# Layer 1's second feed-forward: three pairs on x ahead of its norm, the other 38 units in passes of 512 columns on the normed x

**Profile.** The page is one execution under the profiler, slowest core; times in us unless marked ns, Lnnn a source line. Parts: engine busy times, 40 slices in busy tenths (PEclk is TensorE's granted clock), DMA queues, the critical chain, the costliest instruction groups (busy, mean ns, idle before and its releaser), DMA issues.

```text
span 2373.1 us, 36500 instructions
## 1 busy us (share of the span) xinstructions
PE 2353.3 (99%) x14394; PEld 2041.6 (86%) x14394; DVE 1532.6 (65%) x2603; ACT 1016.6 (43%) x1702; POOL 406.0 (17%) x427
## 2 busy tenths in 40 slices
PE   9999999999999999999999999999999999999998
PEld 6888889777888888988888978999989999999887
DVE  5888765784698865523323586666677665667874
ACT  5222224654522223422223465555456444446663
POOL 2221221240222131111011131121000220000110
PEclk9999999999999999999999999999999999999999
DMA  9566542212366754222332222555534555434553
GB/s 354 195 212 205 183 158 90 64 58 91 120 215 237 245 209 168 92 96 97 98 98 98 80 93 82 187 180 186 170 116 136 176 173 175 154 122 157 191 189 133
DMA packets 97865, 360.76 MB, mean 152 GB/s; under 512 B 11024, under 2 KB 11792, under 8 KB 96544
## 3 DMA queue, kind: packets, MB, share of 16 engines
q1 hardware_dynamic: 75744, 272.84, 34.3%
q0 software_dynamic: 21952, 85.59, 10.1%
HBM read 357.34 MB, written 1.05 MB: 151 GB/s over the span
## 4 chain that ended last, share of the span: by engine, by line
PE 95%; DVE 2%; ACT 1%; issue 1%; DMA 1%; POOL 0%; DVEq 0%; ACTq 0%; POOLq 0%
PE bank L815 26%; PE bank L817 26%; PE bank L816 26%; PE bank L822 6%; PE bank L823 3%; PE bank L1169 1%; PE bank L1139 1%; PE bank L1157 1%; PE bank L1191 1%; DMA arena<-w_mod_first_dram 1%; PE bank L1118 0%; PE bank L1078 0%; ACT ring_high L1396 0%; PE bank L1345 0%; PE bank L1356 0%
## 5 line engine op out<-in xcount | busy, mean ns | idle before, releaser
L1924 DVE TENSOR_TENSOR ring_low<-ring,ring_high 128x1024 fp32r<-128x1024 f32 x520 | 640.1, 1231 | 483.2 <-ACT ring_high L1396 481.0
L815 PE MATMUL bank<-x_parts,ring_high 128*128 128x512 f32 (+2 forms) x2308 | 799.1, 346 | 2.3 <-POOL x_parts L636 1.4
L1396 ACT ACTIVATE ring_high<-ring 128x1024 fp32r<-128x1024 f32 x520 | 547.9, 1054 | 577.1 <-PE bank L817 532.9
L817 PE MATMUL bank<-x_parts,ring_low 128*128 128x512 f32 (+2 forms) x2308 | 786.3, 341 | 0.0
L816 PE MATMUL bank<-x_parts,ring_high 128*128 128x512 f32 (+2 forms) x2308 | 784.9, 340 | 0.0
L815 PEld LDWEIGHTS bank<-x_parts,ring_high 128*128 128x128 f32 x2308 | 434.6, 188 | 68.1 <-issue 13.2
L816 PEld LDWEIGHTS bank<-x_parts,ring_high 128*128 128x128 f32 x2308 | 435.1, 189 | 47.1 <-issue 1.0
L817 PEld LDWEIGHTS bank<-x_parts,ring_low 128*128 128x128 f32 x2308 | 434.6, 188 | 47.3
L646 POOL TENSOR_TENSOR hidden_parts<-fresh,hidden_parts 128x512 fp32r<-128x512 f32 (+2 forms) x132 | 203.6, 1542 | 1006.6 <-ACT hidden_parts L1529 1006.6
L1937 DVE CUSTOM_DVE_ANT_0 mod_products<-mod_ring,csilu 128x1024 bf16<-128x1024 f32 x224 | 303.1, 1388 | 32.4 <-DMA mod_ring<-w_mod_dram 31.4
L815 PE MATMUL bank<-hidden_parts,ring_high 128*128 128x512 f32 (+2 forms) x814 | 280.9, 345 | 0.1
(11 more groups left out here) (268 smaller groups left out, 2757.7 us busy)
## 6 DMA issues: line engine op xcount, KB each, us to landing
ring<-stream_dram SPq DMA_DIRECT2D x517, 512.0 KB, 3.3
mod_ring<-w_mod_dram POOLq DMA_DIRECT2D x128, 512.0 KB, 4.5
arena<-w_mod_first_dram POOLq DMA_DIRECT2D x8, 1024.0 KB, 11.9
ring<-stream_dram POOLq DMA_DIRECT2D x3, 512.0 KB, 10.5
arena<-na_bias_dram POOLq DMA_DIRECT2D x2, 768.0 KB, 11.9
mod_ring<-consts_dram POOLq DMA_DIRECT2D x1, 1076.0 KB, 5.2
resid<-x_dram POOLq DMA_DIRECT2D x2, 512.0 KB, 5.8
resid<-ctx_dram POOLq DMA_DIRECT2D x2, 512.0 KB, 7.0
```

The costliest lines, as they stand in the source:

```text
L815: pe.matmul(out, w[0][:, b], xh, start=start, stop=False)
L817: return pe.matmul(out, w[1][:, b], xh, start=False, stop=stop)
L1396: act.activation(high[:, i % SPLIT], ring[:, u % LOADED], ACT.Copy).then_inc(high_parts, 1)
L1924: dve.tensor_tensor(low[:, u % LOADED], ring[:, u % LOADED], high_f[:, i % SPLIT], ALU.subtract).then_inc(low_parts, 1)
```

**Starting point.**

| | before |
|---|---|
| median of three runs | 2375.81 us (2375.69 to 2375.95) |
| span of the profiled execution | 2373.1 us |
| TensorE busy | 2353.3 us (99%) |
| VectorE busy | 1532.6 us (65%) |
| ScalarE busy | 1016.6 us (43%) |
| GpSimd busy | 406.0 us (17%) |
| gate and up units of the stage | 1501.8 to 1629 us |

**Computes.**

```python
def modulate(h, shift, scale):
    return h * (1.0 + scale) + shift

def swiglu(h, w1, w3, w2):
    return (jax.nn.silu(h @ w1) * (h @ w3)) @ w2

# layer l of the first block, its last step for x:
x = x + mx[5] * (mix_x @ w_out[l])
x = x + 0.5 * mx[8] * swiglu(modulate(rms_norm(x), mx[6], mx[7]), ffn2_w1[l], ffn2_w3[l], ffn2_w2[l])
```

**Change tried.** The stage keeps `early_parts` for its first three pairs (6 units, `EARLY_PAIRS`). Meanwhile VectorE scales x by the modulation and the norm's factor into a free half of `x_parts` (`later_norm`), ScalarE adds the shift and makes the high part (`later_high`, and for odd chunks also the shifted x itself), and the low parts are subtracted by VectorE (even chunks) and GpSimd (odd chunks, `later_low`). The chunks go in three lots, `LATER`: 0 to 2 ahead of pair 0's work on these engines, 3 to 5 ahead of pair 1's, 6 and 7 ahead of pair 2's. From pair 3 on, TensorE takes the other 38 units by `wide_product` on the normed x, after a wait for all eight low parts. ScalarE then copies the second half of each bank out, VectorE adds the halves; no scaling and no shift are needed for these.

```diff
+EARLY_PAIRS = 3
+LATER = [range(0, 3), range(3, 6), range(6, 8)]
...
+        def wide_units(tag, f=0):
+            return tag == ("ffn", 1) or tag == ("ffn2", 1) and f >= EARLY_PAIRS
+        def later_parts():
+            hi, lo = x_parts(N1)
+            place = xf[:, 0:2 * KC * N1].rearrange("p (k c n) -> p k c n", k=2, c=KC)[:, 0, :, NX:N1]
+            return hi[:, :, 0:NX], lo[:, :, 0:NX], place
@@ GpSimd @@
+            def later_low(f):
+                hi, lo, place = later_parts()
+                for c in LATER[f]:
+                    if c % 2:
+                        pool.wait_ge(*when("shifted", ("ffn2", 1), c, "later"))
+                        pool.tensor_tensor(lo[:, c], place[:, c], hi[:, c].bitcast(F32), ALU.subtract).then_inc(
+                            *made("x_low_pool", ("ffn2", 1), c, "later"))
@@ GpSimd, hidden_low @@
                     for f in range(nf):
+                        if tag == ("ffn2", 1) and f < len(LATER):
+                            later_low(f)
                         pool.wait_ge(*when("hidden_high", tag, h, f))
@@ TensorE, ffn @@
+                        if tag == ("ffn2", 1) and f == EARLY_PAIRS:
+                            xh, xl, _ = later_parts()
+                            for c in range(KC):
+                                pe.wait_ge(*when("x_low", ("ffn2", 1), c, "later"))
+                            cols = NX
@@ ScalarE @@
+            def later_high(f):
+                hi, _, place = later_parts()
+                for c in LATER[f]:
+                    shift = mod[:, 1, 0, 6 * KC + c:6 * KC + c + 1]
+                    act.wait_ge(*when("scaled", ("ffn2", 1), c, "later"))
+                    act.activation(hi[:, c], place[:, c], ACT.Identity, bias=shift).then_inc(*made("x_high", ("ffn2", 1), c, "later"))
+                    if c % 2:
+                        act.activation(place[:, c], place[:, c], ACT.Identity, bias=shift).then_inc(
+                            *made("shifted", ("ffn2", 1), c, "later"))
@@ ScalarE, ffn @@
                         if f < nf:
+                            if tag == ("ffn2", 1) and f < len(LATER):
+                                later_high(f)
+                            if wide_units(tag, f):
                                 half_out(tag, "gate", f)
                                 split_ahead(1)
-                            if tag in SCALED_LATE:
+                            if tag == ("ffn2", 1) and wide_units(tag, f):
+                                act.wait_ge(*when("halves_added", tag, "gate", f))
+                                act.wait_ge(*when("hidden", tag, h, f - 2))
+                                act.activation(act_out[:, f % 2, 0:n], squares[:, f % 2, 0:NX], ACT.Silu).then_inc(
+                                    *made("silu", tag, h, f))
+                            elif tag in SCALED_LATE:
@@ VectorE @@
+            def later_norm(f):
+                hi, lo, place = later_parts()
+                for c in LATER[f]:
+                    dve.scalar_tensor_tensor(place[:, c], resid[:, c, META:META + NX],
+                                             mod[:, 1, 0, 7 * KC + c:7 * KC + c + 1], row_scale[:, 0:NX], ALU.mult,
+                                             ALU.mult).then_inc(*made("scaled", ("ffn2", 1), c, "later"))
+                    if c % 2:
+                        e = c - 1
+                        dve.wait_ge(*when("x_high", ("ffn2", 1), e, "later"))
+                        dve.scalar_tensor_tensor(lo[:, e], place[:, e], mod[:, 1, 0, 6 * KC + e:6 * KC + e + 1],
+                                                 hi[:, e].bitcast(F32), ALU.add, ALU.subtract).then_inc(
+                                                     *made("x_low_dve", ("ffn2", 1), e, "later"))
@@ VectorE, ffn @@
+                    if late and g == 0:
+                        dve.wait_ge(*when("rstd", (before, 0)))
+                    if tag == ("ffn2", 1) and g < len(LATER):
+                        later_norm(g)
+                    if tag == ("ffn2", 1) and wide_units(tag, g):
+                        dve.wait_ge(*when("gate", tag, h, g))
+                        halves_added(tag, "gate", g, bank("gate", tag, h, g))
...
+                    if tag == ("ffn2", 1) and wide_units(tag, g):
+                        x = halves_added(tag, "up", g, p)
+                        dve.wait_ge(*when("silu", tag, h, g))
+                        dve.tensor_tensor(fresh[:, g % 2, 0:n], x, act_out[:, g % 2, 0:n], ALU.mult).then_inc(
+                            *made("hidden", tag, h, g))
```

More of the change, by code:

```diff
@@ L638, in norm @@
                         ev.table[("x_low", to, c, g)] = ev.table[("x_low_pool", to, c, g)]
+            def later_low(f):
[5 more added lines that the diff above has]
+                            *made("x_low_pool", ("ffn2", 1), c, "later"))
+                        ev.table[("x_low", ("ffn2", 1), c, "later")] = ev.table[("x_low_pool", ("ffn2", 1), c, "later")]
             def hidden_low(tag, n, parts, l=None):
@@ L1487, in half_out @@
                 act.wait_ge(*when(what, tag, 0, f))
-                if f >= 2:
-                    act.wait_ge(*when("halves_added", what, f - 2))
+                if wide_units(tag, f - 2) and f >= 2:
+                    act.wait_ge(*when("halves_added", tag, what, f - 2))
                 at = 0 if what == "gate" else NX
                 act.activation(squares[:, f % 2, at:at + NX], bank(what, tag, 0, f)[:, NX:2 * NX], ACT.Copy).then_inc(
-                    *made("half_out", what, f))
+                    *made("half_out", tag, what, f))
+            def later_high(f):
[7 more added lines that the diff above has]
+                            *made("shifted", ("ffn2", 1), c, "later"))
             def ffn(tag, n, parts):
@@ L1524, in ffn @@
                                     act.activation(csilu[:, s], csilu[:, s], ACT.Silu).then_inc(*made("c_silu", l, s))
-                            if (tag != ("ffn1", 0) or h or f) and not wide_units(tag):
+                            if (tag != ("ffn1", 0) or h or f) and not wide_units(tag, f):
                                 split_ahead(1)
@@ L2008, in halves_added @@
                 x = squares[:, f % 2, at:at + NX]
-                dve.wait_ge(*when("half_out", what, f))
+                dve.wait_ge(*when("half_out", tag, what, f))
                 dve.tensor_tensor(x, p[:, 0:NX], x, ALU.add).then_inc(
-                    *made("halves_added", what, f, frees=(what, tag, 0, f)))
-                dve.wait_ge(*when("halves_added", what, f))
-                return x
+                    *made("halves_added", tag, what, f, frees=(what, tag, 0, f)))
+                dve.wait_ge(*when("halves_added", tag, what, f))
+                return x
+            def later_norm(f):
[10 more added lines that the diff above has]
+                                                     *made("x_low_dve", ("ffn2", 1), e, "later"))
+                        ev.table[("x_low", ("ffn2", 1), e, "later")] = ev.table[("x_low_dve", ("ffn2", 1), e, "later")]
             def ffn(tag, n, parts, l=None, before=None):
@@ L2019, in ffn @@
                     h, g = f // nf, f % nf
-                    if late:
+                    if late and g == 0:
[5 more added lines that the diff above has]
+                        halves_added(tag, "gate", g, bank("gate", tag, h, g))
+                    elif late:
                         dve.wait_ge(*when("gate", tag, h, g))
                         p = bank("gate", tag, h, g)
-                        if g == 0:
-                            dve.wait_ge(*when("rstd", (before, 0)))
                         if tag == ("ffn2", 1):
```

7 lines of the change are left out of this document (2 added, 5 removed).

**Outcome.** New time over old: 1.004, so close to no change.

The changed kernel takes 2384.69 us (median of 5 runs, 2383.38 to 2388.07) against 2375.74 (2375.69 to 2375.95) for the one before on the same chip: a ratio of 1.004, 95% interval 1.003 to 1.0051. It is slower by 8.9 us; the prediction was 2383.9.

A forecast was written before the change was run, and what follows sets the result against it. TensorE, busy 99% of the span, was taken to bound the kernel, so its idle time adds one for one. To 2375.8 us came 9.3 for the gap and 2.2 for the clock, less 3.4 saved: 2383.9 us, range 2380.0 to 2387.5.

The forecast's parts named there:

- The gap: TensorE at pair 3's gate product waits for chunk 7's low part from 1519.5 to 1528.8 us: 9.3 us lost.
- links 1 to 5: Norm lots 0 to 2 and 3 to 5 with pairs 0 and 1's work on VectorE and ScalarE, ending at 1519.18 us.
- Link 6: VectorE's split, up, product and split for pair 1, 3.27 us as before, ending at 1522.45 us.
- Link 10: GpSimd's subtraction of chunk 7's low part, 0.91 us, and 0.1 to reach TensorE, ending at 1528.8 us.
- The rival that priced this at 2380.5 us: GpSimd's queue does not count: chunk 7 is subtracted once shifted, a gap of 5.9 us; chance 0.05.
- The clock: TensorE's clock halves in the gap, and its return costs 2.2 us; rival without a fall 2381.7 us, chance 0.12.
- The passes of 512 columns: 304 chunks in products of 512 and 256 columns, 350.4 instead of 361.5 ns each: 3.4 us saved.
- The sum: Gap, clock and saving in the stage: 9.3 + 2.2 - 3.4 = +8.1 us, giving 2383.9 us.
- After the gap I charge nothing: Behind TensorE's wait at pair 3, the next units' weights are split in time, so no further loss.
- the norm is hidden: Rival: chunk 7's low part is in time at pair 3, only the saving remains, 2372.4 us; chance 0.05.
- The pauses: VectorE's idle 2.86 and 1.53 us before splits are waits for ScalarE within the chain, so they can't be filled.
- The 2.7 us outside the span: Time before the first and after the last instruction, profiled span 2373.1 against median 2375.81 us; untouched by the change.

The follow-up runs named there:

- experiment 4: Changed kernel, but VectorE subtracts all eight low parts of x, GpSimd none, and ScalarE makes no shifted copies: 2379.11 us.
- experiment 3: Changed kernel, but GpSimd takes the second and third lots' low parts ahead of pair 1's hidden low part: 2381.07 us.
- experiment 1: Changed kernel with EARLY_PAIRS 5 instead of 3, nothing else: 2377.57 us.
- experiment 2: Changed kernel with EARLY_PAIRS 22: the normed x is computed but left unread, all 44 units in three passes of 258 columns: 2379.25 us.
- experiment 12: Changed kernel with five early pairs, lots of 4, 2 and 2, and the norm's work put where VectorE and ScalarE wait: 2371.66 us.
- experiment 5: Changed kernel with 70 unread products of 256 columns on TensorE ahead of its wait for the normed x: 2384.33 us.
- experiment 6: Changed kernel with EARLY_PAIRS 4 instead of 3, nothing else: 2379.5 us.
- experiment 7: Changed kernel with all eight chunks normed in one lot ahead of pair 0's work, instead of three lots: 2378.36 us.

**Why the prediction was right.**

- **The gap, 9.3 forecast, 10.3 measured.** The place, the releaser and the order in front of it came as written. Counted from the stage's own begin (0.7 us later), links 1 to 5 end within 0.1 us of the forecast (1519.18 + 0.7 against 1519.88). Link 6 was put at 3.27 us and took 4.36 (1519.88 to 1524.24): the one link that was clearly mis-sized, and in sum the whole of the error. It was taken over from the kernel before, where GpSimd had one subtraction beside it and not three; experiment 4 shows the contention. The Trainium skill (GPSIMD Engine Reference, "Key points") says that GpSimd shares its memory interfaces with VectorE and contends with VectorE instructions that have two inputs there. The trace agrees: both stretched instructions are of that kind (0.48 to 1.04 us, 1.22 to 1.74). Link 10 came out at about its 1.0 us by luck: the subtraction took 0.72 instead of 0.91, the way to TensorE 0.39 instead of 0.1.
- **GpSimd's order counts:** 3.4 us less wait when it is turned round (experiment 3). The rival that priced this at 2380.5 us described another kernel, and that one took 2381.07.
- **The clock, 2.2 forecast, 2.3 measured,** sized by a return at the run's start, though that is a different return: that the sizes agree is partly luck. It is no constant: 2.9 in a second execution, and 1.5 or nothing behind a wait of 3.2 us. The Trainium skill (TensorE: Matmul & The Clock Gate, "HAM oscillation — how this bites in real kernels") was right that a wait in the middle of a run pays again; the runs add that the same wait pays in one execution and not in the next.
- **The passes of 512 columns, 3.4 forecast, 4.1 measured.** 13.6 ns a chunk instead of 11.1: the form ran at 346.7 ns here, not at the 350.4 of the earlier trace rows, and the old one at 360.3, since the 361.5 of the earlier trace rows counted more than these chunks. The 350.4 too counts two slower units at its stage's start (3.04 and 2.99 us where the later ones take 2.79), so the difference was not as clean as the prediction called it. Nor is the gain sure with the form: 353.3 ns in the profiles of three experiments.
- **The sum.** 8.1 forecast for the stage, 8.4 measured: the total is nearer than its terms, because the 1.0 too little in the gap and the 0.7 too little in the saving partly cancel. That is luck.
- **"After the gap I charge nothing"** came true by the number but for a reason that the text did not see. The added work makes splits of weights late, which costs TensorE 3.3 to 3.5 us (experiments 1 and 2); in the changed kernel, whose sum closes without it, TensorE's standing covered that delay. Charged as a rival of "the norm is hidden", it would have given 2375.8 + 3.3 - 3.4 = 2375.7 instead of 2372.4. The two profiled executions of experiment 1, 2374.94 and 2375.66 us, fit that; its median of 2377.57 does not, and why is open.
- **The pauses can be filled.** The text said they could not, as links of the chain. They can by work put into the pause itself and not in front of the link (experiment 12).
- The 2.7 us outside the span were too much: the executions that were both timed and profiled have 1.8 (2384.07 - 2382.3). The sum doesn't hang on it.

**What to carry to other kernels.**

When work is moved under a busy engine, follow its links through every queue it enters, and then ask a second time what the added work makes late once the first wait is gone: a gap can cover a loss almost as large as the gain. Put such work where its engine already waits, not ahead of an instruction on which another engine's pause hangs. Price a wait of TensorE like those here (3 to 10 us) with the clock on top, as a range: it cost from nothing to 2.9 us.

**What the runs showed of the hardware beyond that.**

Products of 512 and 256 columns in turn ran at one of two paces through this stage: about 346.7 ns a pair (medians of the wide one 391 to 394 ns: the changed kernel and experiments 1, 3, 4, 12) or about 353.3 (median 398: experiments 5, 6, 7). In the second block's last feed-forward the same form settled at a third, 349.2 ns, in every profile. Four programs profiled twice kept theirs, in executions of like time. The slower pace also holds in the stage's down product, for 1 us more. DMA share and the other engines' busy time look alike in both. What chooses the pace is open.
